# One decoder layer in float32 halves: first convolution gate multiplied straight out of PSUM, and a different schedule for the selected key and value rows

### What does this kernel compute?

```
hp = rmsnorm(x, g)
q, k, v, qi, ki, wi, cx, cb, cc, ga, gb = split(hp @ w_in)
attn  = sparse attention: the best 256 keys of each token, chosen by the indexer (qi, ki, wi);
        the sample's keys and values are rows of a paged cache, plus its own four new keys
u     = cc * cx
conv  = w0*u[t-2] + w1*u[t-1] + w2*u[t]          # 3 taps; the last two rows of u are outputs
m     = sigmoid(ga) * (attn @ w_pa) + sigmoid(gb) * ((cb * conv) @ w_pb)
x     = x + m @ w_o
y     = rmsnorm(x + square(relu(rmsnorm(x) @ w1)) @ w2)
```

### What does the change do?

The key rows' pace and `VP` move, so the value rows and the prompt's attention begin one pair later, at pair 31, and three plain pairs follow them in place of four. For the cc pairs, the copy from PSUM on ScalarE (`evac`) is left out; VectorE multiplies each pair from PSUM with cx straight into u, and the matmuls that reuse the banks wait on its semaphore. The bias of the new keys, four small VectorE operations, is made ahead of the selection. The multiplication by cb is made for each pair of convolution tiles, in place of one batch. The gates' waits follow.

```diff
-KP, VP = 15, 30
+KP, VP = 15, 31
 def unit_end(n):
-    return 8 * KP + (3 + 32 * n // 9) // 2
+    return 8 * KP + (3 + 19 * n // 5) // 2
...
+        def evac_done(eng, n):
+            eng.wait_ge(S["win_evac"], n - min(max(n - 20, 0), 4))
+            if n > 20:
+                eng.wait_ge(S["cc_evac"], min(n - 20, 4))
...
-                    pe.wait_ge(S["win_evac"], p - 1)
+                    evac_done(pe, p - 1)
...
-                evac(p, zB[:, CT + i:CT + i + 2, :] if p < 20 else (ccT if p < 24 else cbT)[:, i:i + 2, :])
+                if 20 <= p < 24:
+                    highs(UNIT * p + 12)
+                else:
+                    evac(p, zB[:, CT + i:CT + i + 2, :] if p < 20 else cbT[:, i:i + 2, :])
...
+            rnew = lg[:, UNITS, :]                       # ahead of the selection
+            step(dve.tensor_scalar(rnew, rbr[:, 0, :], const("nd")[:, 0:1], None, ALU.mult))
+            for b in range(1, DT):
+                step(dve.scalar_tensor_tensor(out=rnew, in0=rbr[:, b, :], scalar=const("nd")[:, b:b + 1],
+                                              in1=rnew, op0=ALU.mult, op1=ALU.add))
...
+            def gated(p):
+                i, b = 2 * (p - 20), 2 * (p % 2)
+                dve.wait_ge(S["chunk_used"], UNIT * p + UNIT)
+                if p == 20:
+                    dve.wait_ge(S["nat_done"], 12)
+                    dve.wait_ge(S["win_evac"], 20)
+                dve.tensor_tensor(up[:, i:i + 2, 2:SEQ + 2], PM[:, b:b + 2, 0:SEQ], cx[:, i:i + 2, 0:SEQ], ALU.mult)
+                dve.tensor_tensor(us[:, i:i + 2, :, 2:6], PM[:, b:b + 2, SEQ:TOK].rearrange("p i (b t) -> p i b t", b=DB),
+                                  cx[:, i:i + 2, SEQ:TOK].rearrange("p i (b t) -> p i b t", b=DB), ALU.mult).then_inc(S["cc_evac"], 1)
...
-                elif n == 49:
-                    (waits; up and us from cx and ccT, in 2 + 8 multiplications; ulast)
+                if turn < 24 and unit_end(n) > UNIT * turn + UNIT:
+                    gated(turn)
+                    turn += 1
+                    (after the fourth: ulast)
...
-                    if p == VP + 2 and c == UNIT - 1:
-                        dve.wait_ge(S["win_evac"], 28)
-                        for i in range(0, CT, 2):
-                            m = dve.tensor_tensor(cx[:, i:i + 2, :], cx[:, i:i + 2, :], cbT[:, i:i + 2, :], ALU.mult)
-                        m.then_inc(S["conv_done"], 1)
+                        if i % 2:
+                            dve.tensor_tensor(cx[:, i - 1:i + 1, :], cx[:, i - 1:i + 1, :], cbT[:, i - 1:i + 1, :],
+                                              ALU.mult).then_inc(S["conv_done"], 1)
```

More of the change, by code:

```diff
@@ L272, in build @@
             "win_evac chunk_used vl_pool vl_dve ptf_ready ptw_read newpos_read rbk_ready qn_turned qn_copied q_wide rows_ready oneb_ready oneb_turned oneb_copied "
-            "bias_done bias_copied wh_piece up_ready prod_ready unit_added "
+            "bias_done bias_copied wh_piece cc_evac prod_ready unit_added "
             "pscore_done pscore_relu pscore_acc kp_turned kp_copied sscore_done sscore_relu scomb_done scomb_added "
@@ L797, in _ @@
             pairs(AP0 + H + 1, NPAIR)
-            pe.wait_ge(S["win_evac"], NPAIR)
+            evac_done(pe, NPAIR)
             def mix_turn(t, first):
@@ L1101, in _ @@
                 unit_sums(UNIT * 28 + c)
-            act.wait_ge(S["up_ready"], 1)
-            gate(28)
+            for p in range(28, VP - 1):
+                gate(p)
             highs(UNIT * (VP - 1) + 9)
@@ L1106, in _ @@
             act.activation(lg[:], lg[:], ACT.Exp).then_inc(S["lg_exp"], 1)
-            gate(29)
+            gate(VP - 1)
             act.wait_ge(S["u_out"], 32)
@@ L1120, in _ @@
                     prompt_turned(h - 1)
-                if p in (32, 39):
+                if 32 <= p < 36:
                     highs(UNIT * p + 12)
[L1123 to L1126, removed]
+                    act.wait_ge(S["conv_done"], p - 31)
+                elif p >= 39:
+                    highs(UNIT * p + 12)
+                    act.wait_ge(S["po_done"], 2 if p == 39 else H)
                 gate(p)
@@ L1133, in _ @@
             act.activation(XH[:, 0:CT, :], zB[:, CT:KT, :], ACT.Copy).then_inc(S["xh_ready"], 1)
-            gate(40)
+            gate(41)
             act.wait_ge(S["ot_copied"], 1)
@@ L1137, in _ @@
             act.activation(XH[:, CT:KT, :], zB[:, 0:H, :], ACT.Copy).then_inc(S["xh_ready"], 1)
-            gate(41)
             gate(42)
@@ L1423, in _ @@
             cx = zB[:, CT:KT, :]
+            def gated(p):
[7 more added lines that the diff above has]
+                                  cx[:, i:i + 2, SEQ:TOK].rearrange("p i (b t) -> p i b t", b=DB), ALU.mult).then_inc(S["cc_evac"], 1)
+            turn = 20
             for n in range(UNITS):
@@ L1430, in _ @@
                     dve.tensor_scalar(newsel[:], bank(4, 0, 1), -1.0, -OFF, ALU.add, ALU.mult).then_inc(S["newpos_read"], 1)
+                    dve.wait_ge(S["newpos_read"], 1)
+                    step(dve.tensor_scalar(rnew, rnew, newsel[:, 0:1], None, ALU.add))
                 elif n == NEWKEY:
@@ L1435, in _ @@
                     lows(unit_end(n) + 6)
[L1436 to L1442, removed]
-                elif n == 49:
[L1444 to L1456, removed]
+                    step(dve.scalar_tensor_tensor(out=rnew, in0=qstep_k[:], scalar=QKS, in1=rnew, op0=ALU.mult, op1=ALU.add))
+                if turn < 24 and unit_end(n) > UNIT * turn + UNIT:
+                    gated(turn)
+                    turn += 1
+                    if turn == 24:
+                        dve.wait_ge(S["cc_evac"], 4)
+                        dve.wait_ge(S["nat_copied"], 17)
+                        dve.tensor_copy(ulast[:, :, 0:2], up[:, :, SEQ:SEQ + 2])
+                        dve.tensor_copy(ulast[:, :, 2:18].rearrange("p i (b j) -> p i b j", j=2), us[:, :, :, 4:6]).then_inc(S["ul_ready"], 1)
             past = lg[:, 0:UNITS, :]
@@ L1509, in conv_tile @@
             def conv_tile(i):
+                if i == 0:
+                    dve.wait_ge(S["pads_zero"], 1)
+                    evac_done(dve, 28)
                 pp, ps_ = cx[:, i, 0:SEQ], cx[:, i, SEQ:TOK].rearrange("p (b t) -> p b t", b=DB)
@@ L1542, in _ @@
                     elif p < VP + 3 and c in (2, 3, 6, 7):
-                        conv_tile(4 * (p - VP - 1) + 2 * (c // 4) + c % 4 - 2)
-                    if p == VP + 2 and c == UNIT - 1:
-                        dve.wait_ge(S["win_evac"], 28)
-                        for i in range(0, CT, 2):
-                            m = dve.tensor_tensor(cx[:, i:i + 2, :], cx[:, i:i + 2, :], cbT[:, i:i + 2, :], ALU.mult)
-                        m.then_inc(S["conv_done"], 1)
-            lows(UNIT * 40 + 4)
+                        i = 4 * (p - VP - 1) + 2 * (c // 4) + c % 4 - 2
+                        conv_tile(i)
+                        if i % 2:
+                            dve.tensor_tensor(cx[:, i - 1:i + 1, :], cx[:, i - 1:i + 1, :], cbT[:, i - 1:i + 1, :],
+                                              ALU.mult).then_inc(S["conv_done"], 1)
+            lows(UNIT * 41 + 4)
             dve.wait_ge(S["xh_ready"], 1)
@@ L1553, in _ @@
             m.then_inc(S["xl_ready"], 1)
-            lows(UNIT * 41 + 4)
+            lows(UNIT * 42 + 4)
             dve.wait_ge(S["xh_ready"], 2)
@@ L1573, in _ @@
             low(1, 2)
-            dve.wait_ge(S["win_evac"], NPAIR)
+            evac_done(dve, NPAIR)
             with dve.Fori(0, 4) as t:
```

### Where does the old version spend its time?

One profiled execution on the slowest core, in us unless ns is written; L12 is line 12 of the kernel. 1 busy time (PEld: TensorE's weight loads), 2 busy tenths in 40 slices (PEclk: granted clock), 3 DMA queues, 4 the chain that ended last, 5 costly groups with the idle time before them and its releaser, 6 DMA issues.

```text
span 1795.6 us, 32499 instructions
## 1 busy us (share of the span) xinstructions
PE 1752.8 (98%) x13716; PEld 1700.1 (95%) x13716; DVE 1044.6 (58%) x1149; ACT 682.8 (38%) x801; POOL 588.1 (33%) x463
## 2 busy tenths in 40 slices
PE   8999999999999999999999999999999999999996
PEld 7859998998888899999999999999999999999995
DVE  4559997889988432256446544455444554455444
ACT  5534443543444555333334332233323333333331
POOL 3718778888866668300241000000000000000141
PEclk9999999999999999999999999999999999999998
DMA  6725557988879975644444444444444444444441
GB/s 211 238 67 154 153 165 261 357 302 299 301 271 315 334 256 154 219 164 166 164 164 162 164 165 164 164 164 164 165 164 164 165 164 165 165 166 164 165 165 66
DMA packets 73646, 347.43 MB, mean 193 GB/s; under 512 B 8962, under 2 KB 11138, under 8 KB 52644
## 3 DMA queue, kind: packets, MB, share of 16 engines
q1 hardware_dynamic: 50256, 268.00, 44.2%
q0 software_dynamic: 19584, 71.31, 11.3%
q10 hardware_dynamic: 3700, 6.61, 1.1%
HBM read 339.45 MB, written 6.44 MB: 193 GB/s over the span
## 4 chain that ended last, share of the span: by engine, by line
PE 86%; DVE 11%; POOL 1%; DMA 1%; issue 1%; ACT 0%; POOLq 0%; DVEq 0%; ACTq 0%
PE PM L424 19%; PE PM L426 19%; PE PM L425 19%; PE PM L404 8%; PE PM L406 7%; PE PM L405 7%; DVE lg L1420 2%; DVE kv L1415 2%; PE PM L389 2%; DVE VL L1410 2%; PE PM L761 1%; POOL VL L1673 1%; DVE sp L1480 0%; DMA kv<-cache_v,offs 0%; POOL kv L1687 0%
## 5 line engine op out<-in xcount | busy, mean ns | idle before, releaser
L840 ACT ACTIVATE WH<-wring 128x2048 fp32r<-128x2048 f32 (+1 forms) x163 | 307.3, 1885 | 682.4 <-PE PM L426 678.6
L1564 DVE TENSOR_TENSOR WL<-wring,WH 128x2048 fp32r<-128x2048 f32 x159 | 364.6, 2293 | 340.6 <-ACT WH L840 340.6
L404 PE MATMUL PM<-hH,VH 128*128 128x288 f32 x1408 | 427.5, 304 | 11.7 <-POOL VL L1673 6.9
L1673 POOL TENSOR_TENSOR VL<-wring,VH 128x512 fp32r<-128x512 f32 x292 | 383.0, 1319 | 161.3 <-ACT VH L840 145.5
L405 PE MATMUL PM<-hL,VH 128*128 128x288 f32 x1408 | 417.1, 296 | 0.0
L406 PE MATMUL PM<-hH,VL 128*128 128x288 f32 x1408 | 415.7, 295 | 0.0
L424 PE MATMUL PM<-XH,WH 128*128 128x288 f32 x1280 | 379.2, 296 | 1.5 <-DVE WL L1571 1.5
L424 PE MATMUL PM<-YH,WH 128*128 128x288 f32 x1280 | 378.9, 296 | 0.0
L425 PE MATMUL PM<-YL,WH 128*128 128x288 f32 x1280 | 377.6, 295 | 0.0
L425 PE MATMUL PM<-XL,WH 128*128 128x288 f32 x1280 | 377.6, 295 | 0.0
L426 PE MATMUL PM<-YH,WL 128*128 128x288 f32 x1280 | 376.3, 294 | 0.0
(11 more groups left out here) (253 smaller groups left out, 1585.5 us busy)
## 6 DMA issues: line engine op xcount, KB each, us to landing
wring<-w_in SPq DMA_DIRECT2D x176, 512.0 KB, 4.7
wring<-w_mlp_in SPq DMA_DIRECT2D x64, 1024.0 KB, 5.0
wring<-w_mlp_out SPq DMA_DIRECT2D x64, 1024.0 KB, 5.0
wring<-w_o SPq DMA_DIRECT2D x16, 1024.0 KB, 4.9
wring<-w_pb SPq DMA_DIRECT2D x8, 1024.0 KB, 4.8
wring<-w_pa SPq DMA_DIRECT2D x8, 1024.0 KB
xT<-x_t SPq DMA_DIRECT2D x1, 2304.0 KB, 11.7
out_y_prompt<-G SPq DMA_DIRECT2D x4, 512.0 KB, 2.7
```

Of the source, the lines that this page charges most:

```text
L404: pe.matmul(out, vh, hH[:, k, :], start=(k == 0), stop=False)
L840: return act.activation(out, in_, ACT.Copy, **kw)
L1564: dve.tensor_tensor(WL[:, i % 2], wring[:, i % 2], WH[:, i % 2], ALU.subtract).then_inc(S["wl_ready"], 1)
L1673: pool.tensor_tensor(VL[:, u % 4], r, VH[:, u % 4], ALU.subtract).then_inc(S["vl_pool"], 1)
```

### What were the times without the change?

| what | value |
|---|---|
| median of 3 runs (lowest, highest) | 1798.58 us (1798.44, 1799.53) |
| profiled execution, its span | 1797.41 us, 1795.6 us |
| TensorE busy | 1752.8 us, 98% |
| VectorE busy | 1044.6 us, 58% |
| ScalarE busy | 682.8 us, 38% |
| GpSimd busy | 588.1 us, 33% |
| chain that ended last | TensorE 86%, VectorE 11%, GpSimd 1% |

### What happened to the run time?

About level: a run takes 0.35% less time than it did.

The changed kernel took 1793.28 us (median of 6 runs, 1791.17 to 1795.01), the kernel before 1799.07 us (6 runs, 1798.44 to 1801.53). The ratio is 0.9965 with an interval of 0.9954 to 0.9975: 6.3 us, or 0.35%, faster. The profiled execution took 1791.17 us, its span is 6.2 us shorter than that of before.

The account below looks back on a forecast made before the run. TensorE was taken to bound the kernel almost everywhere, VectorE from 380 to 500 us. Of some 14 us lost there, 9 were to come back, giving 1789.5 us, between 1784.5 and 1794.5 us.

Parts of the forecast that it names:

- the side that had 0.91: Whole kernel: faster by over 0.2%, chance 0.91; the same had 0.06 and slower 0.03.
- VectorE sets the end there: From 380 to 500 us VectorE, busy 117 of 120 us, sets the end; some 14 us are lost over 8 pairs.
- near 4 by the clock: From 380 to 500 us, the part of the 14 us lost put down to a mean clock of 0.97.
- The pace brings VectorE to TensorE's pace: Same stretch, one pair more: VectorE's 13.5 us per pair falls to 12.8 or 11.6, against TensorE's 12.55.
- the prediction's two cases: VectorE per pair at the new pace: 12.8 us with low halves as slow as before, 11.6 us with 0.75 us ones.
- The gate no longer stops VectorE in one block: The gate's block, 3.4 us of large multiplications and small ones behind, comes in four pieces of about 1 us.
- ScalarE's four copies were off the path: ScalarE loses four copies from PSUM, which were off the path; no size given.
- 9 of 14 us come back: From 380 to 500 us, 9 of the 14 us lost return; a few stay because the two engines remain close.
- The multiplication from PSUM holds up the reuse of its banks: Strongest way to slower: TensorE held up once a pair, new waits of 15 us, 1804 us; slower had 0.03.

### Why was the prediction right, and where its steps were wrong?

The time, 1793.28 us, lies inside the stated 1784.5 to 1794.5 us, near its slow end, and faster by 0.35% is on the side that had 0.91. The forecast of 1789.5 us was 9 us faster; measured were 6.3.

**The main cause** of the 6.3 us is that VectorE has less to do for each pair of weight tiles, in the stretch in which it sets TensorE's pace: some 12.75 us where it was 13.97 (an estimate from the window of 380 to 500 us), beside the 12.80 us that TensorE takes for an undisturbed pair. The whole change took what the stretch loses, the time beyond 12.80 us for each pair from 21 on, from 15.6 to 7.5 us. This came in two parts. The slower pace of the key rows, with the old gate and the late bias, made the kernel 3.1 us faster (3.4 us in the stretch). The new gate and the early bias at the old pace made it 5.2 us faster (4.9 us in the stretch). In the stretch the parts add up to the whole; their times, 8.3 us together for 6.3, allow that within their intervals and don't show it. Both keep the multiplication by cb in pieces, which no run takes alone.

**VectorE sets the end there:** right. Before, VectorE was busy for 117 of 120 us. But of TensorE's 9 us of idle time only 5.5 were waits for low halves; 2.1 were a wait of the transposes for the end of the gate's block and 1.4 one in the softmax. And 15.6 us were lost over nine pairs, where the prediction had reckoned 14 over eight; its terms, 9 us of idle time and near 4 by the clock, make 13.

**The pace brings VectorE to TensorE's pace:** right. Of the prediction's two cases, 12.8 us of VectorE in a pair with low halves as slow as before and 11.6 with fast ones, the first came about: a low half took 1.30 us after 1.34, because 16 of 18 ended 0.56 us behind a subtraction of GpSimd that they overlapped. The pair of TensorE was taken as 12.55 us; it is 12.80, so the two engines were level and no room was left. The pace was worth about 3 us.

**The gate no longer stops VectorE in one block:** here the reason was incomplete. The wait for the block's end, 2.1 us before and 3.5 with the slower pace alone, is gone with the pieces. But with the gate cut into the same four pieces and multiplied from a copy in SBUF, the kernel was only 1.8 us faster than before, no more than the pace alone gives. Where the operand lies decided: a piece of 128 x 512 takes 0.68 us from PSUM and 1.40 us in the mean from SBUF, and all four pieces with their small ones 3.6 and 7.6 us. In the trace the three multiplications with both operands in SBUF that began in one of GpSimd's subtractions ended 0.56 to 0.57 us behind it; those that read PSUM took 0.68 us in the midst of one. The Trainium skill, in "SBUF — State Buffer", section "SBUF: two separate sides", says that a VectorE operation with two SBUF inputs and a GpSimd operation that reads SBUF take a shared pair of ports as an exclusive lock: whichever starts first has it for the whole instruction, and the other fully blocks. The trace agrees: the piece from SBUF that began ahead of GpSimd took 0.68 us and GpSimd's subtraction was longer, and the three that began behind it took 1.62 to 1.66 us.

**ScalarE's four copies were off the path:** no wait of TensorE from 380 to 500 us ended in ScalarE. But the copies put the gate's operand into SBUF. From there the gate took VectorE 5.4 us as a block and 7.6 in pieces, and 3.6 from PSUM.

**9 of 14 us come back:** 8.1 of 15.6 did in the profiled stretch. What remains is one stall of 4.1 us in pair 24, 2.5 us in the pair of the softmax, and under 1 us in two others. The 4.1 us (2.4 of idle time, the rest at the lower clock) aren't due to a single operation: with the new keys' product moved 11 units earlier that pair lost nothing, but the stretch still lost 6.6 us. Another 1.3 us went ahead of the stretch, in the profiled execution: TensorE was idle for 3.57 us between 280 and 300 us in both kernels, but only in the changed one did the granted clock stand at 0.91 in the 20 us behind it. A further 0.6 us went in the value rows.

**The multiplication from PSUM holds up the reuse of its banks:** this way to a slower kernel didn't come about. No wait of TensorE from 280 to 560 us ends in it, and it is done 0.81 us after it begins.

That the bias made early is worth about 1 us rests on the pairs of one trace each; the times don't separate it from nothing.

### What carries over to other kernels?

When VectorE and GpSimd share elementwise work, look at where the operands lie before counting elements: an operand read from PSUM, where the matmul left it, kept VectorE out of GpSimd's way, and the multiplication behind the copy to SBUF, which looked free on ScalarE, took half as long again as a block and twice as long in pieces. When an engine off TensorE paces it, add up its work per tile pair against TensorE's; cutting its work into pieces took one stall away here and brought others where pieces with both operands in SBUF met GpSimd.

### What did the runs show of the hardware?

Small operations wait as well. With the gate in pieces from SBUF, a product of 128 x 64 elements took 1.32 us where it met a subtraction of GpSimd, and 0.21 us three times where it met none. A copy of 128 x 128 elements within SBUF took 1.99 us there and ended 0.09 us behind a subtraction; in the changed kernel the same copy took 0.22 us. And GpSimd doesn't always come first: a gate piece of VectorE that began 0.25 us ahead of a subtraction kept its 0.68 us, and the subtraction took 1.59 us in place of 1.30.

A stall of TensorE costs more than its length. In the changed kernel it was idle for 2.38 us up to 419.5 us, and from 420 to 425 us the granted clock was 0.67 in the mean: at levels of 2.4 and 1.2 GHz that is 3.3 us at the lower one, which costs 1.7 us more. But the clock doesn't always fall. Each of the seven profiled kernels spent 19.1 us on pair 15, with the stall between 280 and 300 us in it; behind it pair 16 took 18.4 us in four of them and 19.9 us in three. The changed kernel (19.9) and the one with the new keys' product moved (18.4) have the same code up to there, so it isn't the code alone. What decides it was not found.
